# Scheduling attention's filler by a running account of three engines' times, with finer tasks around it

### What does this kernel compute?

```python
h = modulate(rms_norm(x, norm1_g), shift1, scale1)
b_gate, c_gate, u, q, k, v = split(h @ w_in)       # each 512 wide
y_conv = b_gate * causal_depthwise_conv(c_gate * u, conv_w)   # 3 taps
q, k = rms_norm(q, q_norm_g), rms_norm(k, k_norm_g)           # 8 heads of 64
y_attn = stick_breaking_attention(q, k, v)
mix = concat(rms_norm(y_conv, conv_out_g), rms_norm(y_attn, attn_out_g))
x = x + gate1 * (mix @ w_out)
h2 = modulate(rms_norm(x, norm2_g), shift2, scale2)
x = x + gate2 * (square(relu(h2 @ w_ff1)) @ w_ff2)            # 4096 wide inside
```

### What does the change do?

`plan()` no longer spends a credit in each step. It keeps a modelled time of each engine (`pe`, `act`, `dve`), adds the durations of the step's units and tasks from tables, and takes the next task whose inputs and whose bank will be there when TensorE gets to it; it chooses the bank too. The tasks are reordered: within a tile the last V and the first Q and K come first, the convolution is mixed with the rest. Three kinds of task become finer: the convolution's taps become two tasks on VectorE (`CA`, `CB`) apart from the product they follow; norm rows of tiles 2 and 3 are taken one block of 128 tokens at a time; the second norm's reciprocal root (`NR`) is taken per two blocks. The first half of FFN's second product waits for the first half of its input and weights alone. A bank that held a QB sum is released after ScalarE's first reading of it. Some loads are issued in another order. What is computed is the same.

```diff
-RATES = (9.8, 9.6, 9.2, 9.0)
+
+
+PE_US = {"T": 0.45, "Q": 0.86, "QB": 0.3, "V": 0.86, "C": 0.86, "SC": 0.65, "SA": 0.65, "B": 0.9, "O": 0.86, "N": 0.45, "F1": 0.86, "F2": 0.86}
+ACT_US = {"Q": 0.6, "QB": 1.25, "XR": 0.5, "RS": 0.5, "NR": 0.5}
+DVE_US = {"T": 0.5, "QB": 0.75, "V": 0.7, "SC": 0.16, "SA": 0.16, "B": 0.3, "O": 0.75, "N": 0.5, "F1": 1.4, "F2": 1.4, "X": 1.25, "XN": 0.7,
+          "W": 1.25, "CA": 1.25, "CB": 0.9, "NS": 1.25, "NN": 0.75, "AF": 0.3}
+C_US = (0.7, 0.85, 1.15)
+BANK_US = {"F1": 0.7, "F2": 0.7, "C": 0.7}
+LUMPS = ("X", "XR", "XN", "W", "CA", "CB", "NS", "NN")
+HOP = 0.12
+PACE = 2.2
 PB_PRE = (0, 1, 2, 3, 4, 5, 6, 7)
...
-def qv_tasks(t):
-    out = []
-    for m in range(4):
-        out += [("Q", t, m, 0), ("Q", t, m, 1), ("V", t, m, 0), ("V", t, m, 1), ("Q", t, 4 + m, 0), ("Q", t, 4 + m, 1)]
-    return out
+def qv_first(t):
+
+    return [("Q", t, m, h) for m in (0, 4) for h in range(2)] + [("V", t, m, h) for m in (3, 2, 1, 0) for h in range(2)]
+
+
+def qv_rest(t):
+    return [("Q", t, m, h) for m in (1, 5, 2, 6, 3, 7) for h in range(2)]
...
+def blocks(t, p):
+
+    return range(2 * p, 2 * p + 2) if t < 2 else range(p, p + 1)
+
...
     if k == "X":
-        return [(("XR",) + task[1:], 2 if task[1] > 1 else 1), (("XN",) + task[1:], 3 if task[1] > 1 else 2)]
+        return [(("XR",) + task[1:], 1), (("XN",) + task[1:], 2)]
+    if k == "C" and task[3:] == (1, 1):
+        return [(("CA",) + task[1:3], 1), (("CB",) + task[1:3], 2)]
...
-        if task[2] == 3:
-            out += [(("NR", task[1]), 3)]
+        if task[2] % 2:
+            out += [(("NR", task[1], task[2] // 2), 3)]
         return out
...
-        return [(("T", t, 7), 1)]
+        return [(("T", t, 7), 1)] + ([(("CB", t, task[2]), task[4])] if task[3] == 2 else [])
...
-        return [(("RS", t), 1), (("W", 7), 1)]
+
+        return [(("RS", t), 1), (("W", 7), 1)] + ([(("C", 2, 3, 2, 1), 8)] if t == 0 else [])
     if k == "NN":
-        return [(("NR", t), 1)] + ([(("N", t - 1, 7), 1)] if t else [(("NN", 0, task[2] - 1), 1)] if task[2] else [])
+        return [(("NR", t, task[2] // 2), 1)] + ([(("N", t - 1, 7), 1)] if t else [])
...
     if k == "F2":
-        return [(("F1", t, 7, 1), 2), (("B", 11, 1), 1)]
+        return [(("F1", t, 7, 1), 0), (("B", 11, 1), 1)]
     return []
 
...
-    q = mix(qv_tasks(1), c0[:6]) + c0[6:] + trans(2) + mix(qv_tasks(2), c1[:10]) + c1[10:] + trans(3) + mix(qv_tasks(3), c2)
-    q += mix([("W", kc) for kc in range(8)], c3) + [("RS", 0)] + out_tasks(0) + [("B", ci, h) for ci in (10, 11) for h in range(2)] + norm2_tasks(0)
-    xq = [("X", t, p) for t in (2, 3) for p in (0, 1)]
+    q = qv_first(1) + mix(qv_rest(1), c0) + trans(2) + qv_first(2) + mix(qv_rest(2), c1) + trans(3) + qv_first(3) + mix(qv_rest(3), c2[:12])
+    ws = [("W", kc) for kc in range(8)]
+    q += c2[12:] + c3 + [("RS", 0)] + out_tasks(0) + [("B", ci, h) for ci in (10, 11) for h in range(2)] + norm2_tasks(0)
+    xq = [("X", t, b) for t in (2, 3) for b in range(4)]
     rs = [("RS", 1), ("RS", 2)]
     bs = [("B", ci, h) for ci in range(4, 10) for h in range(2)] + [("AF",)]
     for s in range(4):
         q += f1_tasks(s) + f2_tasks(s)
-    sa = {}
-    credit = 0
-    for n, (i, c, kb) in enumerate(UNITS):
-        if kb == 0:
-            sa[first + n + 6] = ("SA", i, c)
+
+
+    pe = act = dve = 0.0
+    u_t, sp_t, r_t, b_t, a_t, o_t, z_t, ya_t = {}, {}, {}, {}, {}, {}, {}, {}
+    done, sq_t, end = {}, {}, {}
+    for task in placed:
+        done[task] = 0.0
...
+    urgent = []
+    paid, owed = 0.0, 0.0
...
+        while len(sched) <= s:
+            sched.append([])
+        before = sched[s - 1] if n else []
+
+        m = n - 3
+        if 0 <= m < NU and UNITS[m][2] > 0:
+            pe = max(pe, r_t[m] + HOP) + 0.43 * width(m) + 0.03
+        m = n - 2
+        if 0 <= m < NU:
+            pe = max(pe, sp_t[m] + HOP) + 0.43 * width(m) + 0.03
...
+        m = n - 1
+        if 0 <= m < NU:
+            act = max(act, z_t[m] + HOP, a_t.get(m - 3, 0.0) + HOP) + act_unit(m)
+            u_t[m] = act
+        for task in before:
...
+        m = n - 2
+        if 0 <= m < NU:
+            act = max(act, b_t[m] + HOP, a_t.get(m - 1, 0.0) + HOP) + act_unit(m)
+            r_t[m] = act
...
+            o_t[m] = pe
+        m = n - 3
+        if 0 <= m < NU:
+            dve = max(dve, r_t[m] + HOP, o_t.get(m - 2, 0.0)) + a_unit(m)
+            a_t[m] = dve
+        for task in before:
+            us = dve_us(task)
+            if us:
+                dve = max(dve, end.get(task, 0.0) + HOP if task[0] != "QB" else done[task] + HOP, 0.0 if task in end else inputs(task) or 0.0) + us
+                g = group_of(task)
+                b = bank_of.get(("Q",) + task[1:] if task[0] == "QB" else g)
+                if b is not None:
+                    bank_t[b] = dve - us + BANK_US.get(task[0], us) + HOP
+                done[task] = dve
+            elif task not in done and not (task[0] in ("Q", "V", "C", "F1", "F2") and task[-1] == 0):
+                done[task] = end.get(task, pe)
...
+            z_t[n] = pe
+
+        goal = max(r_t.get(n - 2, 0.0), sp_t.get(n - 1, 0.0) - 0.43 * width(n - 2))
+        owed += PACE * (0.35 + (width(n) or 0.5)) / 1.2
+        room = 3.5 - a_unit(n - 2) - max(0.0, dve - pe)
+        spare = 1.9
         if xq and ready(xq[0], s):
-            q.insert(0, xq.pop(0))
+            urgent.append(xq.pop(0))
         if rs and ready(rs[0], s):
-            q.insert(0, rs.pop(0))
-        if bs and n >= 6 and ready(bs[0], s):
-            q.insert(0, bs.pop(0))
-        credit -= run(q, s, credit, True)
+            urgent.append(rs.pop(0))
+        if ws and not any(e[0] == "W" for e in urgent) and ready(ws[0], s):
+            urgent.insert(0, ws.pop(0))
+        if bs and n >= 6 and not any(e[0] == "B" for e in urgent) and ready(bs[0], s):
+            urgent.insert(0, bs.pop(0))
+        while True:
+            pick = None
+            seen = set()
+            for task in urgent + q:
+                k = task[0]
+                if k in seen or k in ("F1", "F2") and seen & {"F1", "F2"}:
+                    continue
+                if len(seen - {e[0] for e in urgent}) > 3:
+                    break
+                at = inputs(task) if task in urgent or ready(task, s) else None
+                if k == "SA":
+                    at = ya_t[task[1:]] + HOP if n >= 2 else None
+                g = group_of(task)
+                if at is None or k == "AF" and not ready(task, s):
+                    seen.add(k)
+                    continue
+                if k in PE_US:
+                    b = bank_of.get(g)
+                    if b is None:
+                        b = min(bank_t, key=lambda e: (bank_t[e], e))
+                        at = max(at, bank_t[b])
+                    if at > max(pe + 0.1, goal - 0.2):
+                        seen.add(k)
+                        continue
+                if (dve_us(task) > room + 0.3 or ACT_US.get(k, 0.0) > spare) and (k not in PE_US or pe >= goal - 0.3):
+                    seen.add(k)
+                    continue
+                pick = (task, at, b if k in PE_US else None)
+                break
+            if pick is None or pe >= goal and paid >= owed and pick[0] not in urgent:
+                break
+            task, at, b = pick
+            g = group_of(task)
+            (urgent if task in urgent else q).remove(task)
+            sched[s].append(task)
+            placed[task] = s
+            urgent += [f for f, lag in follow(task)]
+            if task[0] in ("Q", "V", "C", "F1", "F2") and task[-1] == 0:
+                other = task[:-1] + (1,)
+                q.remove(other)
+                urgent.insert(0, other)
+            room -= dve_us(task)
+            spare -= ACT_US.get(task[0], 0.0) if not (task[0] == "Q" and task[3] == 0) else 0.0
+            if b is not None:
+                pe = max(pe, at) + PE_US[task[0]]
+                paid += PE_US[task[0]]
+                end[task] = pe
+                bank_of[g] = b
+                bank_t[b] = 1e9
+        if not sched[s]:
+            pe += 0.4
+        sched[s].sort(key=lambda e: e[0] in LUMPS)
+        paid = max(paid, owed - 2.5)
     step = first + NU + 6
     mid_end = step
-    q += rs + [("RS", 3)]
+    q = urgent + q + rs + [("RS", 3)]
     nn, n2 = lambda t: norm2_tasks(t)[:4], lambda t: norm2_tasks(t)[4:]
     q += out_tasks(1) + out_tasks(2) + nn(1) + out_tasks(3)[:8] + n2(1) + nn(2) + out_tasks(3)[8:] + f1_tasks(4)[:4] + n2(2) + f1_tasks(4)[4:] + nn(3)
     q += f2_tasks(4) + n2(3) + f1_tasks(5) + f2_tasks(5) + f1_tasks(6)
...
-                    cand = [b for b in PB_MID if b not in held]
+                    cand = [MID_BANK[g]]
+                    assert MID_BANK[g] not in held, g
...
+        for kc in range(2, 8):
+            sp.wait_ge(v_ev, VEV[("W", kc - 2)])
```

(162 more changed lines are left out.)

6 lines of the change are left out of this document (2 added, 4 removed).

### What did one profiled run look like?

One profiled execution on the slowest core, in us unless ns is written; L12 is line 12 of the kernel. 1 busy time (PEld: TensorE's weight loads), 2 busy tenths in 40 slices (PEclk: granted clock), 3 DMA queues, 4 the chain that ended last, 5 costly groups with the idle time before them and its releaser, 6 DMA issues.

```text
span 1097.4 us, 17223 instructions; the slowest of 8 cores (1080.6 to 1097.4 us)
## 1 busy us (share of the span) xinstructions
PE 984.7 (90%) x5152; PEld 423.3 (39%) x5152; DVE 702.3 (64%) x1053; ACT 551.9 (50%) x755; POOL 38.3 (3%) x54
## 2 busy tenths in 40 slices
PE   0489899888889889988999999999999999999998
PEld 0243343333333333323334333344444444444443
DVE  0265546665756568877777777787754565556657
ACT  3156676577768767776777777435212111111110
POOL 1000001000000000010000000001000000000000
PEclk9998777789999999999999999999999999999999
DMA  9997555011000032552555555444505513500013
GB/s 180 187 206 124 99 78 72 6 40 39 1 1 1 1 116 77 90 75 48 76 78 78 78 77 78 150 158 69 87 1 77 77 15 62 78 1 1 1 77 153
DMA packets 38023, 79.98 MB, mean 73 GB/s; under 512 B 1712, under 2 KB 13104, under 8 KB 37936
## 3 DMA queue, kind: packets, MB, share of 16 engines
q0 software_dynamic: 29472, 48.24, 29.4%
q1 hardware_dynamic: 8464, 30.66, 8.3%
HBM read 118.73 MB, written 8.39 MB: 116 GB/s over the span
## 4 chain that ended last, share of the span: by engine, by line
PE 77%; ACT 6%; issue 6%; DVE 6%; DMA 4%; DVEq 0%; ACTq 0%; POOL 0%; another core or an unknown queue 0%; POOLq 0%
PE ps L782 20%; PE ps L768 20%; PE ps L697 6%; PE ps L822 5%; PE ps L666 5%; PE ps L744 4%; DMA arena<-w_in 4%; PE ps L836 4%; PE ps L812 4%; PE ps L799 4%; ACT arena L963 3%; PE ps L684 2%; ACT arena L955 2%; DVE arena L1157 1%; PE ps L803 1%
## 5 line engine op out<-in xcount | busy, mean ns | idle before, releaser
L1157 DVE TENSOR_TENSOR arena<-arena 128x1024 bf16<-128x1024 f32 (+3 forms) x160 | 170.0, 1063 | 117.5 <-ACT arena L955 117.0
L782 PE MATMUL ps<-arena 128*128 128x512 bf16 x1024 | 227.3, 379 | 3.5 <-DVE arena L1128 3.4
L768 PE MATMUL ps<-arena 128*128 128x512 bf16 x1024 | 227.6, 379 | 0.8 <-ACT arena L926 0.8
L955 ACT ACTIVATE arena<-ps 128x1024 f32<-128x1024 f32 (+3 forms) x160 | 143.2, 895 | 151.2 <-PE ps L822 133.8
L932 ACT ACTIVATE arena<-ps 128x512 f32<-128x512 f32 x96 | 57.3, 597 | 231.3 <-PE ps L768 229.6
L1128 DVE TENSOR_TENSOR arena<-arena 128x512 bf16<-128x512 f32 x128 | 88.6, 692 | 101.7 <-ACT arena L932 98.0
L963 ACT ACTIVATE arena<-arena 128x1024 bf16<-128x1024 f32 (+3 forms) x160 | 147.3, 921 | 0.0
L782 PEld LDWEIGHTS ps<-arena 128*128 128x128 bf16 x1024 | 98.1, 98 | 122.8 <-issue 8.8
L946 ACT ACTIVATE arena<-ps 128x1024 f32<-128x1024 f32 (+3 forms) x160 | 142.2, 889 | 5.5 <-PE ps L803 5.4
L768 PEld LDWEIGHTS ps<-arena 128*128 128x128 bf16 x1024 | 98.0, 98 | 120.5 <-issue 6.2
L697 PE MATMUL ps<-arena 128*128 128x512 bf16 x384 | 103.6, 409 | 8.9 <-DVE arena L991 3.5
(11 more groups left out here) (93 smaller groups left out, 668.1 us busy)
## 6 DMA issues: line engine op xcount, KB each, us to landing
arena<-w_ff POOLq DMA_DIRECT2D x28, 1024.0 KB, 15.7
arena<-x SPq DMA_DIRECT2D x16, 512.0 KB, 8.5
arena<-w_ada POOLq DMA_DIRECT2D x16, 512.0 KB, 6.8
out<-arena SPq DMA_DIRECT2D x16, 512.0 KB, 2.6
arena<-x SPq DMA_DIRECT2D x3, 2048.0 KB, 11.2
arena<-w_ada POOLq DMA_DIRECT2D x2, 2048.0 KB, 30.0
arena<-w_out SPq DMA_DIRECT2D x8, 512.0 KB, 3.4
arena<-w_in POOLq DMA_DIRECT2D x3, 1024.0 KB, 54.5
```

What stands on the lines that cost most here:

```text
L768: last = pe.matmul(bank(BANK[g]), lhsT=ring[base + h][:, kc % 4, ffc * 128:(ffc + 1) * 128], rhs=h2T[t][:, kc, :], start=kc == 0, stop=kc ...
L782: last = pe.matmul(bank(BANK[g]), lhsT=gT[s % 2][:, ffc, tbi * 128:(tbi + 1) * 128], rhs=ring[base + 2 + h][:, ffc % 4, fh * 512:(fh + 1) ...
L955: act.activation(out=r_v[:, :, qlo:512], in_=BP[:, :, qlo:512], func=AF.Exp, scale=-1.0).then_inc(a_r, 1)
L1157: dve.tensor_tensor(out=a_v[n % 2][:, :, qlo:512], in0=u_v[n % 3][:, :, qlo:512], in1=r_v[:, :, qlo:512], op=ALU.mult).then_inc(v_a, 1)
```

### What were the times without the change?

| what | before |
|---|---|
| median of 3 runs | 1098.74 us (1089.69 to 1102.87) |
| profiled execution: its own time | 1099.04 us |
| its span on the slowest core (core 5) | 1097.4 us |
| spans of the 8 cores | 1080.6 to 1097.4 us |
| busy on core 5: TensorE / VectorE / ScalarE | 984.7 / 702.3 / 551.9 us (90 / 64 / 50%) |
| mean granted TensorE clock, cores 0 and 1 / cores 2 to 7 | 0.992 / 0.959 to 0.964 |

### What did the forecast say?

The prediction took TensorE to bound attention's steps, from about 90 to 715 us. Winning 20 us of its idle time, with the FFN's half inputs adding nearly nothing, gave 1098.7 - 20 = 1079 us, 8 times in 10 between 1062 and 1102 us.

### Did it help?

The edit cost 1.4% of the run time.

The changed kernel took 1112.28 us (median of 20 runs) against 1098.56 us for the kernel before, timed beside it. The medians differ by 1112.28 - 1098.56 = 13.7 us. The ratio of the two is 1.014, with a 95% interval of 1.0107 to 1.0174: the change makes the kernel slower by 1.4%. Ratios, here and in the experiments, leave out the runs in which one die ran slower than the other, or both slower than usual (two of these 20, over 1220 us); of the other 18 runs ten took 1112.0 to 1115.5 us, each with a pair of cores at a mean clock of 0.943 to 0.952, and eight, with all cores at 0.968 or more, took 1100.6 to 1101.7 us.

What follows compares the result with a forecast made beforehand.

Steps and rivals of the forecast that it cites:

- the products stay the same, so only TensorE's idle time can be won: Attention's steps, about 90 to 715 us: TensorE bounds; 51.8 us of its idle time stand in the first three stretches.
- a few: New waits where the modelled times are off, given no size of their own, counted only toward ending near 1103 us.
- the forecast's slower outcome: Lower clock in the next 300 us plus a few new waits: near 1103 us; slower by over 2% had chance 0.08.
- The term that was put at nothing: Added waits: the sum 1098.7 - 20 = 1079 us holds no term for them.
- half of the 39 us: First three stretches idling like the last (2.7%) would gain 39 us; half, 20 us, expected as Q, norm, convolution load VectorE, ScalarE.
- The clock: Strongest way to slower: denser filler brings core 5's 0.80 clock to the next 300 us, TensorE needing some 17 us more.

### Why was the prediction wrong?

The kernel was forecast at 1079 us, 20 us faster than before, and took 1112.3 us, 13.7 us or 1.4% more than before.

**The main cause** is two stalls of TensorE on transfers that come too late for the new order of tasks: 16.5 us near 422 us, where VectorE needs the second gate's bias row, and 10.4 us near 700 us, where the fourth FFN step needs its second weights. With the row issued right after the last output-weight task the changed kernel took 1095.3 instead of 1112.3 us; with the loads of x for tiles 2 and 3 held behind the weights it took 1101.9 us; with both, 1082.9 us, against 1099.7 us for the kernel before beside it. Together the stalls cost 29.4 us by the medians, more than the 16.8 us that the rest of the change gains; compared on cores with a like mean clock, they cost 31 us and the rest gains 17 to 18 us.

**The step that failed** is "the products stay the same, so only TensorE's idle time can be won", with a sum that took idle time away and added none. It counted the waits that stood in the profile of before and never asked which transfers the new order moves; new waits appeared only as "a few", in the forecast's slower outcome. The term that was put at nothing measured 29.4 us. Where the loads stand could be read in the diff and the kernel; how long they would take could not. `plan()` models three engines and no queue of transfers. Before, the eight tasks that scale the output weights were mixed with the last tile's convolution, and the second gate's products came only after the first output products; the row, issued at about 446 us, landed in 4.3 us, long before VectorE read it at 480 us. Now the scaling tasks are taken as soon as they are ready, and the gate's product follows the last of them in four steps, one step ahead of the convolution product for which SyncE's list still waits before it issues the row. The second stall comes from the new pace of filler: attention's end moved ahead of the FFN steps, and with it the loads of x (6 MB) moved from 35 us behind the weights' issue to 14 us ahead of it.

**The gain was sized well, in part by luck.** 20 us were forecast, half of the 39 us that would come if the stretches from 90 to 550 us idled as little as the plain FFN work behind them; 16.8 us were measured once the loads were in time. The mechanism held: on the cores with the lower clock and no records missing TensorE's idle time over the whole kernel fell from 110 to 113 us before to 91 to 92 us with both loads in time, while it was busy for 984 to 987 us in both. But the half was chosen and not worked out. The waits for banks fell nearly to nothing: the idle time before the products of Q and K went from 9.0 to 0.1 us, that before the convolution from 8.6 to 17.6 - 16.5 = 1.1 us. What stood against it is that some waits moved: TensorE's idle time before the running sum, mostly on ScalarE's logarithm, rose from 9.6 to 16.6 us. And on the cores with the higher clock the same products took longer, 966 to 970 us against 960 us before, which took back 7 to 10 of the 24 us of idle time that were won there.

A third dip shows where more could be had. In the 15 us from 385 to 400 us TensorE stood for 6 us, as three pieces of the kernel after show (below). The new list has seven steps in a row there with no product of filler, six of them with one scaling task each, on VectorE; TensorE stood for ScalarE's results of the attention units (5.7 us). In the 10 us behind it the clock fell to 0.71 and 0.66. The dip is still there with both loads in time (5.8 us).

```profile
385.00:390.00 5.00, 2.76 (x14) 0.72 (x12) 4.49 (x5) 4.92 (x6) 0.00 (x0) 1.00 0.45 150
390.00:395.00 5.00, 3.33 (x18) 0.94 (x16) 3.92 (x4) 4.84 (x6) 0.00 (x0) 1.00 0.45 168
395.00:400.00 5.00, 2.94 (x19) 1.02 (x18) 4.46 (x5) 3.58 (x8) 0.00 (x0) 0.95 0.64 210
```

**The clock**, named as the strongest way to a slower kernel, was not it. The stretch from 90 to 250 us runs at 0.82 on the slowest core against 0.80 before, and the next one at 0.99 against 0.98; the lower clock did not spread. With both loads in time the kernel's slowest core has a mean clock of 0.959 against 0.962 before. Where the clock fell anew, TensorE had been standing: 0.50 during the first stall. The slower outcome came by another way than the one that was forecast for it, and the 1103 us given as its time were too few. The price of the clock was misread as well: the forecast took 143.05 us at 0.80 on core 5 and 134.36 us at 0.99 on core 0 as the time of about the same work, but in these rows core 5 ran 825 products and core 0 895. The cores with that stretch at 0.80 or 0.81 had spans 12 to 17 us longer than the two without; by that, 300 us more at this clock would cost some 27 us, an estimate, and not 17.

What stays open: how the 16.8 us divide between the scheduler, the taps as tasks of their own and the FFN's half inputs, which no run takes apart; and why a pair of cores has the lower or the higher clock in a run.

### What carries over to other kernels?

When tasks are moved in time, list the transfers that each needs and that each releases, and find for every one where its issue stands in its queue's list, before counting the waits that go: a schedule that models the compute engines alone runs into the queues. A load behind a wait in an in-order list is bound to that wait even where it does not need it, so put it ahead of the wait: that gave back 17.0 us here. To put the small load ahead of the large ones, but at the same late moment, gave back 4.9 us. A large load that starts earlier because its space is free earlier can delay the one that is needed first. And when medians of the slowest core are compared, look at the clocks of the cores: if a run can have none at the lower clock, its median mixes two levels.

### What did the runs show of the hardware?

The same 512 KB row, broadcast to 128 partitions, landed 3.6 us after its issue alone (3.4 to 3.8 us on the eight cores), 8.9 us with 2 MB of x issued right behind it and 1 MB of weights from the other queue ahead of it (7.6 to 9.7 us), and 14.4 us behind that x, with the same weights ahead (13.5 to 15.5 us). Being first in its own queue did not keep it from the traffic around it.

A standstill of TensorE cost more than its own length. Compared on cores of like mean clock, the first stall cost 19.4 us for 16.5 us of wait, and the second 11.8 us where the wait fell from 10.4 to 1.7 us, by 8.7 us: some 3 us each on top. Both together cost 31 us for 25 us of wait; TensorE's busy time for the same 5152 products was 5 us longer with the stalls than without (971 to 975 us against 966 to 970 us on the cores with the higher clock and no records missing). The slow products right behind the stalls show it: 14 in the 5 us after the first at a granted clock of 0.61, then 27 at 1.00; after the second 17 at 0.65, then 25:

```profile
710.00:715.00 5.00, 5.00 (x17) 1.85 (x16) 2.32 (x4) 0.00 (x0) 0.00 (x0) 0.65 0.00 0
715.00:720.00 5.00, 5.00 (x25) 2.25 (x24) 3.97 (x7) 0.00 (x0) 0.00 (x0) 1.00 0.29 119
```

The clocks of neighbouring cores go in pairs. In the profiled run of the changed kernel cores 4 and 5 had 0.947 and 0.952 and spans of 1111.0 and 1107.3 us, the other six 0.971 to 0.977 and 1092.8 to 1099.7 us, with the same program; by the medians of all runs the lower clock cost 12 us in the kernel before and 13 to 14 us in the changed kernel and its variants.
